# Attention scores of two units issued head by head on both row halves, with new step orders for three engines

## The chip, the cores and the metric

The kernel runs on one core of a Trainium2 chip. The metric is the device time of one execution in microseconds (us), as the median of several runs. The engines are TensorE (PE: matrix products and transposes, with its weight loads shown apart as PEld), VectorE (DVE), ScalarE (ACT), GpSimd (POOL) and SyncE (SP), which here only starts transfers.

## The reference

One decoder layer over 256 positions of width 1024. Cut to what matters here:

```
h  = x @ w_in                                   # three head groups share one projection
NSA: 8 heads (2 kv groups): selected, window and compressed branches, gated
     s = q k^T * scale ; p = softmax(s + mask) ; o = p v          ("sel", "win")
DSA: 4 heads share one k/v: the indexer picks 64 keys, same attention ("dsa")
MEM: 4 heads attend to 256 memory tokens                           ("mem")
x1 = LayerNorm(alpha * x + concat(o) @ w_out)
y  = PEER(x1): queries, top-16 x top-16 sub-keys, 128*128 experts, weighted sum
out = LayerNorm(alpha * x1 + y)
```

## The kernel before, in words

Everything up to x1 is called the front here; it ends about 176 us into the execution. Behind it come the PEER queries (to about 246 us), the experts' input products (to about 642 us, with the gates built beside them by GpSimd, VectorE and ScalarE) and the experts' output products.

The front's attention is cut into 20 units (`UNITS`, L132). A unit is a block of 128 query positions (t = 0 or 1), a kind (sel, win, dsa, mem), a kv group g and a few heads. Units 0 to 3 have four heads and 128 keys, units 4 and 5 two heads and 128 keys, units 6 to 19 two heads and 256 keys. Each unit goes through six steps on three engines:

- `scores(u)` (PE, L606): one product per head, of 64 rows (the head's width), into PSUM bank u % 2, one unit after the other. It waits until the bank's unit of before, u - 2, has been read by VectorE (for mem units: by ScalarE). All heads of a sel or win unit lie in one half of the array's rows: 0 to 63 for g = 0, 64 to 127 for g = 1. The heads of a dsa or mem unit too (even heads low, odd heads high).
- `maxima(u)` (DVE, L1325): adds the mask, copies the scores to SBUF and takes the row maximum.
- `exps(u)` (ACT, L951): the exponentials.
- `turn(u)` (PE, L634): transposes the probabilities into PSUM bank 2, which all turns and `turn_out` share.
- `save_turn(u)` (ACT, L962): copies them to SBUF.
- `outputs(u)` (PE, L643): products with v.

An fp32 product shows as two weight loads and two matmul records in the trace, a transpose as one.

Between these steps PE has other work: the projection and memory products, generators that `advance(work, n)` moves on by n products; `turn_later(q)` (the second block's tokens are transposed through bank 3, each waiting for the copy of the one before, `save_tokens`); `index_scores` and `index_later` (the indexer, 32 rows a product, neighbours in different quarters of the rows); `compress_hidden`, `compress_kv`, `cmp_scores`, `cmp_turn`, `cmp_out` (the compressed branch, all in bank 3); `turn_out` and `mix` (the output projection, `mix(0)` and `mix(1)`, 16 products of 512 columns each).

The order of the steps is written out by hand in loops over u, one for each engine (PE L740 to L820, ACT L1002 to L1058, DVE L1446 to L1514). Every engine works in that order; semaphores tie them together. `TURNS` (L141) lists the order in which bank 2 is used. SP's queue waits in the front for `pe_proj` (then loads w_out and five query weights), `pe_hid`, `idx_read` and `neg_ready` of the last dsa unit.

Of the kernel before, what the change touches and what calls it, by code (L numbers as in the profile page):

```python
# [15 lines left out]
P = 128  # L16
# [3 lines left out]
KD = D // P  # L20
# [40 lines left out]
DONE = [5, 8]  # L61
# [28 lines left out]
def constants():  # L90
# [8 lines left out]
    for at, half in ((0, 8), (8, 4)):  # L99
# [41 lines left out]
TURNS = ([("u", u) for u in range(16)] + [("o", 0, 0), ("u", 16), ("o", 0, 1)]  # L141
         + [("u", u) for u in range(17, NU)] + [("o", 1, 0), ("o", 1, 1)]
# [4 lines left out]
def peer_layer_kernel(nc, x, xT, memT, positions, w_tok, w_memq, w_memk, w_memv, w1k, w1v, w2k, w2v, peT,  # L147
                      w_out, ln1, wq, subk, uT, pv, ln2, consts, out):
    with ExitStack() as ctx:
# [309 lines left out]
        def _(pe):  # L459
# [146 lines left out]
            def scores(u):  # L606
                t, k, g, heads = UNITS[u]
                w = width(t, k)
                if u == 0:
                    pe.wait_ge(relu_done, 4)  # L610
                elif k == "mem":
                    pe.wait_ge(mem_saved, 4)
                elif u == FIRST1:
                    pe.wait_ge(tr_saved, 6)
                if u >= 2:
                    if UNITS[u - 2][1] == "mem":
                        pe.wait_ge(exp_done, u - 1)
                    else:
                        pe.wait_ge(neg_ready, u - 1)
                q0, q1 = t * P, (t + 1) * P  # L620
                for i, j in enumerate(heads):
                    if k in ("sel", "win"):
                        r = slice(64 * g, 64 * g + 64)
                        ops = (TT[r, NQ + j, q0:q1], TT[r, KS if k == "sel" else KW, 0:w])
                    elif k == "dsa":
                        r = slice(64 * (j % 2), 64 * (j % 2) + 64)
                        ops = (TT[r, DQ + j // 2, q0:q1], TT[r, KDD, 0:w])
                    else:
                        r = slice(64 * (j % 2), 64 * (j % 2) + 64)
                        ops = (mq[r, 0, j // 2, q0:q1], mq[r, 1, j // 2, :])  # L630
                    last = mm(ps[:, u % 2, i * w:(i + 1) * w], *ops, i == 0, True)
                last.then_inc(pe_s, 1)
# [110 lines left out]
            filler = chain(project(DONE[0], DONE[1]), memory(0), memory(1))  # L743
            advance(filler, 7)
            turn_tokens()
            advance(filler, 4)
            index_scores()
            advance(filler, 3)
            scores(0)
            scores(1)  # L750
            advance(filler, 6)
            for u in range(FIRST1):
                if u + 2 < FIRST1:
                    scores(u + 2)
                turn(u)
                if u < 4:
                    advance(filler, 4)
                elif u == 4:
                    turn_later(0)
                    advance(filler, 2)  # L760
                    turn_later(1)
                    advance(filler, 2)
                else:
                    turn_later(2)
                    scores(6)
                    advance(filler, KD)
                    turn_later(3)
                    scores(7)
                outputs(u)

            mix0 = mix(0)
            hidden = compress_hidden()
            keys = chain(memory(2), memory(3))
            values = chain(memory(4), memory(5))
            for u in range(FIRST1, NU):
                if u + 2 < NU:
                    scores(u + 2)
                turn(u)
                if u == 6:
                    index_later(0)  # L780
                if u == 7:
                    index_later(1)
                if u in (8, 9):
                    for _ in range(KD):
                        advance(hidden, 2)
                        advance(keys, 1)
                if 10 <= u <= 13:
                    advance(values, 4)
                if u == 14:
                    cmp_turn(0)  # L790
                if u == 15:
                    cmp_out(0)
                if u == 16:
                    turn_out(0, 1)
                    advance(mix0, 6)
                if u == 17:
                    advance(mix0, 4)
                if u == 18:
                    cmp_turn(1)
                    advance(mix0, 3)  # L800
                if u == 19:
                    cmp_out(1)
                    advance(mix0, 3)
                outputs(u)
                if u == 10:
                    compress_kv()
                if u == 12:
                    cmp_scores(0)
                if u == 15:
                    turn_out(0, 0)  # L810
                if u == 16:
                    cmp_scores(1)

            turn_out(1, 0)
            mix1 = mix(1)
            advance(mix1, KD)
# [79 lines left out]
        def _(act):  # L896
# [107 lines left out]
            for q in range(4):  # L1004
                save_tokens(0, q)
            save_projection(1, 1)
            for i in range(4):
                index_relu(0, i)
            exps(0)
            save_projection(1, 2)  # L1010
            exps(1)
            for u in range(FIRST1):
                save_turn(u)
                if u < 4:
                    exps(u + 2)
                if u == 0:
                    save_projection(1, 3)
                elif u == 3:
                    save_memory(0)
                elif u == 4:  # L1020
                    save_tokens(1, 0)
                    save_tokens(1, 1)
                elif u == 5:
                    save_tokens(1, 2)
                    save_memory(1)
                    save_tokens(1, 3)
                    exps(6)
                    exps(7)
            for u in range(FIRST1, NU):
                save_turn(u)  # L1030
                if u == 6:
                    index_relu(1, 0)
                    index_relu(1, 1)
                if u == 7:
                    index_relu(1, 2)
                    index_relu(1, 3)
                if u + 2 < NU:
                    exps(u + 2)
                if u in (8, 9):
                    save_memory(u - 6)  # L1040
                if u in (11, 13):
                    save_memory(4 + (u == 13))
                if u == 9:
                    compress_gelu()
                if u == 12:
                    cmp_exp(0)
                if u == 14:
                    save_cmp(0)
                if u == 15:
                    save_out_turn(0, 0)  # L1050
                if u == 16:
                    save_out_turn(0, 1)
                    cmp_exp(1)
                if u == 18:
                    save_cmp(1)
# [103 lines left out]
        def _(dve):  # L1159
# [288 lines left out]
            index_sum(0)  # L1448
            maxima(0)
# [3 lines left out]
            for u in range(FIRST1):  # L1453
                if u + 2 < FIRST1:
                    maxima(u + 2)
                if u < 2:
                    for _ in range(3):
                        index_round(0)
                if u == 1:
                    index_bias(0)  # L1460
                    weights(0, "sel")
                    scale_selected(0)
                if u == 2:
                    rope(1)
                if u == 3:
                    weights(0, "win")
                    add_window(0)
                if u == 5:
                    maxima(6)
                    maxima(7)  # L1470
            for u in range(FIRST1, NU):
                if u == 13:
                    index_bias(1)
                if u + 2 < NU:
                    maxima(u + 2)
                if u == 6:
                    compress_input()
                if u == 7:
                    index_sum(1)
                if u == 11:  # L1480
                    compress_save()
                if 8 <= u <= 11:
                    index_round(1)
                    index_round(1)
                if u == 9:
                    weights(1, "sel")
                    scale_selected(1)
                if u == 12:
                    cmp_shift(0)
                    cmp_probs(0)  # L1490
                if u == 13:
                    weights(1, "win")
                    add_window(1)
                if u == 15:
                    add_compressed(0)
                    weights(0, "mem")
                    scale_pair(0)
# [245 lines left out]
```

## Time and profile before

| | |
|---|---|
| Runs | 1016.32, 1017.05, 1017.16 us; median 1017.05 |
| Profiled execution | 1016.7 us, span of its instructions 1014.9 us |
| Granted TensorE clock | 0.998 of full speed |
| Busy share of the span | PE 98%, weight loads 86%, DVE 74%, ACT 51%, POOL 28% |
| Chain that ended last | PE 70%, POOL 27%, DVE 2%, ACT 1% |

The busy share counts an engine as busy while any of its instructions runs, so a PE at 98% may still leave part of its rows unused. The chain is followed back from the last instruction; what it passes through is what set the end. The trace names lines of helpers: all products have line L461, `turn` L640, `turn_later` L540, `turn_out` L680, `cmp_turn` L595, `turn_x1` L709.

### The profile page before, as it was taken

To read this page: it belongs to the slowest core of one execution; us is meant where nothing else is said; L and a number is where in the kernel's file an instruction comes from. 1 tells how busy PE (TensorE), PEld (TensorE's weight loads), DVE (VectorE), ACT (ScalarE), POOL (GpSimd) and SP (SyncE) were. 2 spreads that over 40 slices of the span, in tenths; PEclk is the share of its full clock that TensorE was granted. 3 is DMA by queue.
4 is the path that set the end of the run, shared out by engine and by line. 5 is a ranking of instruction groups with operands and counts; after the bars stand their busy time and mean duration, and the time that the engine had idled before them with its cause. 6 is when DMAs were issued, how large, how long until landed. Compare 5 with 4: busy or idle time off the path is not lost.

```text
span 1014.9 us, 17475 instructions
## 1 busy us (share of the span) xinstructions
PE 994.6 (98%) x6258; PEld 869.4 (86%) x6258; DVE 749.5 (74%) x1864; ACT 518.3 (51%) x1099; POOL 287.7 (28%) x363
## 2 busy tenths in 40 slices
PE   9999999999999999999999999999999999999996
PEld 3468865999999999999999999988888888888885
DVE  1166453788989778889999999766666666666668
ACT  1245432233444678888888878634334334334341
POOL 1000000000000089999999999300000000000000
PEclk9999999999999999999999999999999999999999
DMA  9733200683555544444444444575555555555551
GB/s 330 322 145 126 84 22 0 206 312 130 185 187 188 179 155 167 164 149 167 158 156 166 150 155 154 203 254 190 198 193 189 198 194 189 196 196 187 197 176 42
DMA packets 48757, 176.52 MB, mean 174 GB/s; under 512 B 5136, under 2 KB 6176, under 8 KB 47520
## 3 DMA queue, kind: packets, MB, share of 16 engines
q1 hardware_dynamic: 48272, 173.82, 49.3%
q0 software_dynamic: 400, 1.58, 0.4%
q8 instruction: 51, 0.84, 0.3%
q14 instruction: 34, 0.28, 0.1%
HBM read 174.33 MB, written 1.05 MB: 173 GB/s over the span
## 4 chain that ended last, share of the span: by engine, by line
PE 70%; POOL 27%; DVE 2%; ACT 1%; issue 0%; DVEq 0%
PE ps L461 68%; POOL hot L447 18%; POOL pair L443 9%; PE ps L640 1%; DVE xs L1694 0%; DVE xs L1688 0%; DVE arena L1682 0%; DVE xs L1679 0%; PE ps L680 0%; PE ps L540 0%; ACT hi L1000 0%; PE ps L709 0%; PE ps L529 0%; DVE lo L1420 0%; DVE hi L1420 0%
## 5 line engine op out<-in xcount | busy, mean ns | idle before, releaser
L461 PE MATMUL ps<-x1hl,hi 128*128 128x256 f32 x2248 | 373.2, 283 | 0.9 <-DVE lo L1420 0.9
L461 PEld LDWEIGHTS ps<-x1hl,hi 128*128 128x128 f32 x2248 | 329.8, 192 | 1.1 <-DVE lo L1420 1.1
L461 PE MATMUL ps<-hi,ahl 128*128 128x512 f32 x992 | 265.3, 389 | 0.0
L1128 ACT CAST hi<-slab 128x1024 fp32r<-128x1024 f32 x128 | 135.1, 1055 | 204.8 <-PE ps L461 204.6
L461 PE MATMUL ps<-x1hl,lo 128*128 128x256 f32 x824 | 233.1, 283 | 0.0
L461 PEld LDWEIGHTS ps<-hi,ahl 128*128 128x128 f32 x992 | 186.0, 188 | 38.8
L443 POOL TENSOR_SCALAR pair<-slab 128x128 fp32r<-128x128 f32 x128 | 93.8, 744 | 353.9 <-DVE slab L1597 353.7
L447 POOL TENSOR_SCALAR hot<-slab 128x128 fp32r<-128x128 f32 x224 | 192.4, 874 | 0.0
L461 PEld LDWEIGHTS ps<-x1hl,lo 128*128 128x128 f32 x824 | 158.1, 192 | 0.0
L1638 DVE TENSOR_TENSOR lo<-slab,hi 128x1024 fp32r<-128x1024 f32 x128 | 156.0, 1219 | 0.0
L461 PE MATMUL ps<-lo,ahl 128*128 128x512 f32 x496 | 152.7, 389 | 0.0
L1420 DVE TENSOR_TENSOR lo<-slab,hi 128x1024 fp32r<-128x1024 f32 x103 | 130.0, 1263 | 25.4 <-ACT hi L1000 25.3
L1000 ACT CAST hi<-slab 128x1024 fp32r<-128x1024 f32 x128 | 133.4, 1042 | 0.0
L461 PE MATMUL ps<-arena 128*128 128x128 f32 (+6 forms) x806 | 112.4, 294 | 1.9 <-DVE arena L1171 1.4
L1650 DVE CAST ahl<-arena 128x256 fp32r<-128x256 f32 x124 | 36.5, 295 | 102.4 <-PE ps L461 102.4
L461 PEld LDWEIGHTS ps<-arena 128*128 128x128 f32 (+2 forms) x806 | 98.4, 192 | 13.6 <-issue 8.2
L461 PEld LDWEIGHTS ps<-lo,ahl 128*128 128x128 f32 x496 | 93.1, 188 | 19.3
L461 PE MATMUL ps<-arena,slab 128*128 128x512 f32 (+2 forms) x256 | 91.8, 503 | 1.4 <-ACT slab L972 1.4
L461 PEld LDWEIGHTS ps<-arena,slab 128*128 128x128 f32 x256 | 45.1, 191 | 43.1 <-issue 39.8
L1605 DVE TENSOR_SCALAR pair<-slab 128x128 fp32r<-128x128 f32 x256 | 77.9, 364 | 0.0
L1079 ACT ACTIVATE arena<-ps 128x256 f32<-128x256 f32 (+41 forms) x123 | 37.8, 308 | 57.1 <-PE ps L461 57.1
L1652 DVE TENSOR_TENSOR ahl<-arena,ahl 128x256 fp32r<-128x256 f32 x124 | 52.8, 426 | 4.2
(197 smaller groups left out, 846.4 us busy)
## 6 DMA issues: line engine op xcount, KB each, us to landing
slab<-in_uT SPq DMA_DIRECT2D x128, 512.0 KB, 3.2
slab<-in_pv SPq DMA_DIRECT2D x128, 512.0 KB, 3.2
arena<-in_wq SPq DMA_DIRECT2D x32, 512.0 KB, 5.5
arena<-in_w_tok SPq DMA_DIRECT2D x2, 2048.0 KB, 16.3
arena<-in_w_out SPq DMA_DIRECT2D x1, 4096.0 KB, 13.4
arena<-in_w_tok SPq DMA_DIRECT2D x4, 512.0 KB, 8.2
arena<-in_w_tok SPq DMA_DIRECT2D x1, 1792.0 KB, 19.0
slab<-in_xT SPq DMA_DIRECT2D x4, 256.0 KB, 7.3
```

Of the source, the lines that this page charges most:

```text
L443: ins = nc.gpsimd.tensor_scalar(pair[:, g % 2, q, 1, :], iota, tbl[:, 4 * g + q, 0:1], None, ALU.is_equal)
L447: ins = nc.gpsimd.tensor_scalar(hot2[:, g % 2, q, :], iota, tbl[:, 4 * g + q, 1:2], None, ALU.is_equal)
L461: return nc.tensor.matmul(o, lhsT, rhs, start=start, stop=stop, skip_group_check=True)
L640: last = nc.tensor.transpose(ps[:, 2, b * P:(b + 1) * P], xb[u % 3][:, b * P:(b + 1) * P], ident)
L1000: nc.scalar.copy(hi[:, c % UH, :], u_raw(c)).then_inc(u_hi, 1)
L1079: ins = nc.scalar.activation(arena[:, c * S + n:(c + 1) * S], ps[:, c % 2, n:S], ACT.Gelu)
L1128: nc.scalar.copy(hi[:, v_hi_slot(c), :], raw[:, v_slot(c), :]).then_inc(v_hi, 1)
L1420: v.tensor_tensor(u_rest_of(c), u_raw(c), hi[:, c % UH, :].bitcast(F32), ALU.subtract).then_inc(u_lo, 1)
L1605: ins = v.tensor_scalar(pair[:, g % 2, q, part, :], iota, tbl[:, 4 * g + q, 0:1], tbl[:, 4 * g + q, 2 + part:3 + part], ALU.is_equal, ALU. ...
L1638: v.tensor_tensor(lo[:, v_slot(c), :], raw[:, v_slot(c), :], hi[:, v_hi_slot(c), :].bitcast(F32), ALU.subtract).then_inc(v_lo, 1)
L1650: v.tensor_copy(o[:, 0, :], a).then_inc(a_hi, 1)
L1652: v.tensor_tensor(o[:, 1, :], a, o[:, 0, :].bitcast(F32), ALU.subtract).then_inc(a_lo, 1)
```

## The change

`scores(u0)` now issues two units, u0 and u0 + 1, after waiting for the banks of both. It sorts their products by head number and then by unit, so that neighbours lie in different halves of the rows and in different banks. In the second block the sel and win units are ordered so that the two kv groups alternate. The loops of the three engines are replaced by lists of steps in a new order.

```diff
-         + [(1, kind, g, hs) for kind in ("sel", "win") for g in range(2) for hs in PAIRS]
+         + [(1, kind, g, hs) for kind in ("sel", "win") for hs in PAIRS for g in range(2)]
...
-            def scores(u):
-                t, k, g, heads = UNITS[u]
+            def scores(u0):
+                jobs = []
+                for u in (u0, u0 + 1):
+                    t, k, g, heads = UNITS[u]
...
+                        jobs.append((i, u - u0, ps[:, u % 2, i * w:(i + 1) * w], ops))
+                for i, odd, o, ops in sorted(jobs, key=lambda job: job[:2]):
+                    last = mm(o, *ops, i == 0, True)
+                    if i == len(UNITS[u0 + odd][3]) - 1:
+                        last.then_inc(pe_s, 1)
```

TensorE's new order, cut:

```diff
+            filler = chain(project(DONE[0], DONE[1]), *map(memory, range(6)))
...
+            advance(filler, 4)
+            scores(0)
+            advance(filler, 4)
+            scores(2)
+            turn(0)
...
+            turn_later(1)
+            advance(filler, 1)
+            turn(5)
+            turn_later(2)
+            turn_later(3)
+            scores(6)
+            outputs(4)
+            outputs(5)
+            scores(8)
+            turn(6)
+            index_later(0)
...
+            turn(8)
+            advance(hidden, 16)
+            outputs(8)
...
+            scores(14)
+            compress_kv()
+            turn(12)
+            advance(filler, 4)
+            cmp_scores(0)
...
+            scores(16)
+            outputs(13)
+            turn(14)
+            outputs(14)
+            cmp_turn(0)
+            turn(15)
+            cmp_out(0)
+            outputs(15)
+            turn_out(0, 0)
+            scores(18)
+            turn_out(0, 1)
+            advance(mix0, 4)
+            turn(16)
...
+            outputs(19)
+            advance(mix0, 1)
             turn_out(1, 0)
-            mix1 = mix(1)
-            advance(mix1, KD)
+            advance(mix0, 1)
+            advance(mix1, 8)
             turn_out(1, 1)
             advance(mix1, 4)
             turn_x1(0)
```

ScalarE's new order, cut to the parts that the text below speaks of:

```diff
+            save_turn(4)
+            save_tokens(1, 1)
+            save_tokens(1, 2)
+            save_turn(5)
...
+            exps(15)
+            save_turn(13)
+            save_turn(14)
+            save_memory(5)
+            exps(16)
+            save_cmp(0)
+            save_turn(15)
```

VectorE's, likewise:

```diff
+            maxima(6)
+            maxima(7)
+            compress_input()
+            maxima(8)
+            maxima(9)
...
+            maxima(14)
+            compress_save()
+            index_bias(1)
+            maxima(15)
+            cmp_shift(0)
+            cmp_probs(0)
```

`TURNS` changes in one place: both `turn_out` of the first block now stand between the turns of unit 15 and unit 16.

## Rows read from the trace of the kernel before

**Rows 1.** Busy time by stretch: us; PE, PEld, DVE, ACT, POOL (count); clock; DMA

```profile
46.50:176.30 129.80, 127.14 (x690) 92.90 (x689) 64.57 (x269) 54.16 (x159) 0.00 (x0) 1.00 0.19 74
```

**Rows 2.** Timeline, PE, two adjoining heads' blocks of 128 keys: start, us, what, count

```profile
55.19 1.71 PE L461 MATMUL ps<-arena 64*128 64x128 f32 x16
56.83 1.98 PE L461 MATMUL ps<-arena,slab 128*128 128x512 f32 x4
...
61.75 1.16 PE L461 MATMUL ps<-arena 64*128 64x128 f32 x8
62.84 0.66 PE L640 MATMUL ps<-slab,arena 128*128 128x128 f32 x4
```

**Rows 3.** Timeline, PE, scores of unit 18 between two groups of transposes

```profile
138.04 0.66 PE L680 MATMUL ps<-slab 128*128 128x128 f32 x4
138.62 1.13 PE L461 MATMUL ps<-arena 64*128 64x256 f32 x4
```

**Rows 4.** Timeline, PE and PEld, `index_later(0)` between transposes and outputs

```profile
87.35 0.66 PE L640 MATMUL ps<-slab,arena 128*128 128x128 f32 x4
...
87.93 0.73 PEld L461 LDWEIGHTS ps<-arena 32*128 32x128 f32 x8 [0.17 <-issue]
89.00 0.19 PEld L461 LDWEIGHTS ps<-arena 128*128 128x128 f32 x1 [0.33 <-ACT arena L968]
```

**Rows 5.** Timeline, PE, the waits behind transposes; idle time in brackets

```profile
132.73 0.38 PE L595 MATMUL ps<-slab,arena 128*128 128x128 f32 x2
133.57 0.32 PE L461 MATMUL ps<-arena 128*128 128x64 f32 x1 [0.46 <-ACT arena L968]
...
139.68 0.66 PE L640 MATMUL ps<-slab,arena 128*128 128x128 f32 x4
141.10 0.63 PE L680 MATMUL ps<-slab 128*128 128x128 f32 x4 [0.77 <-ACT arena L968]
...
163.14 0.61 PE L680 MATMUL ps<-slab 128*128 128x128 f32 x4
164.52 0.67 PE L461 MATMUL ps<-arena,slab 128*128 128x512 f32 x1 [0.77 <-ACT slab L972]
```

**Rows 6.** Timeline, PE, hidden and key products in turn, then value products alone

```profile
95.33 0.53 PE L461 MATMUL ps<-arena,slab 128*128 128x30 f32 x4
96.21 0.53 PE L461 MATMUL ps<-arena,slab 128*128 128x30 f32 x4
...
114.35 1.89 PE L461 MATMUL ps<-slab 128*128 128x256 f32 x8
116.08 1.00 PE L461 MATMUL ps<-arena 128*128 128x64 f32 x8
```

**Rows 7.** Timeline, the copies, maxima and scores around a unit's hand-over

```profile
83.00 1.13 PE L461 MATMUL ps<-arena 64*128 64x256 f32 x4
...
84.17 0.42 DVE L1337 CUSTOM_DVE_ANT_0 arena<-ps,slab 128x256 f32<-128x256 f32 x1 [3.29 <-PE ps L461]
84.98 0.17 DVE L1341 TENSOR_SCALAR slab<-slab 128x2 f32<-128x2 f32 x1
...
119.83 0.16 DVE L1288 COPY slab<-ps 64x15 f32<-64x15 f32 x1
120.19 1.85 DVE L1293 COPY arena<-ps 32x64 f32<-32x64 f32 x8
...
132.41 0.37 ACT L912 COPY arena<-ps 128x256 f32<-128x256 f32 x1
...
138.73 0.59 ACT L972 COPY slab<-ps 128x512 f32<-128x512 f32 x1 [0.80 <-PE ps L680]
```

**Rows 8.** The chain in order of time, behind the front: start, us, what, count

```profile
246.16 107.03 PE ps L461 x890
...
358.32 1.27 POOL pair L443 x2
...
642.35 357.97 PE ps L461 x1636
```

More of the change, by code:

```diff
@@ L140 @@
 DSA1 = 16
-TURNS = ([("u", u) for u in range(16)] + [("o", 0, 0), ("u", 16), ("o", 0, 1)]
-         + [("u", u) for u in range(17, NU)] + [("o", 1, 0), ("o", 1, 1)]
+TURNS = ([("u", 0), ("u", 1), ("u", 2), ("u", 3), ("u", 4), ("u", 5), ("u", 6), ("u", 7),
[2 rows of a table added]
          + [("x", 0, 0), ("x", 0, 1), ("x", 1, 0), ("x", 1, 1)])
@@ L742, in _ @@
                 pass
-            filler = chain(project(DONE[0], DONE[1]), memory(0), memory(1))
+            filler = chain(project(DONE[0], DONE[1]), *map(memory, range(6)))
+            hidden = compress_hidden()
+            mix0, mix1 = mix(0), mix(1)
             advance(filler, 7)
             turn_tokens()
+            advance(filler, 3)
+            index_scores()
             advance(filler, 4)
-            index_scores()
-            advance(filler, 3)
-            scores(0)
-            scores(1)
@@ L751, in _ @@
-            advance(filler, 6)
[L752 to L812, printed above, removed]
@@ new lines, in _ @@
+            scores(0)
+            advance(filler, 4)
+            scores(2)
+            turn(0)
+            advance(filler, 6)
+            outputs(0)
+            turn(1)
+            advance(filler, 2)
+            turn(2)
+            advance(filler, 1)
+            outputs(1)
+            advance(filler, 2)
+            scores(4)
+            outputs(2)
+            advance(filler, 4)
+            turn(3)
+            advance(filler, 3)
+            outputs(3)
+            turn_later(0)
@@ new lines, in _ @@
+            turn(4)
+            advance(filler, 3)
+            turn_later(1)
+            advance(filler, 1)
+            turn(5)
[7 more added lines that the diff above has]
+            index_later(0)
+            outputs(6)
+            turn(7)
+            index_later(1)
+            scores(10)
+            outputs(7)
+            turn(8)
+            advance(hidden, 16)
@@ new lines, in _ @@
+            outputs(8)
+            advance(filler, 1)
+            advance(hidden, 4)
+            advance(filler, 3)
+            turn(9)
+            advance(filler, 8)
+            advance(hidden, 12)
+            advance(filler, 3)
+            outputs(9)
+            advance(filler, 1)
+            turn(10)
+            scores(12)
+            turn(11)
+            advance(filler, 6)
+            outputs(10)
+            outputs(11)
+            scores(14)
+            compress_kv()
+            turn(12)
@@ new lines, in _ @@
+            advance(filler, 4)
+            cmp_scores(0)
+            advance(filler, 4)
+            outputs(12)
+            advance(filler, 1)
+            turn(13)
+            advance(filler, 1)
+            scores(16)
[10 more added lines that the diff above has]
+            advance(mix0, 4)
@@ L814, in _ @@
+            turn(16)
+            advance(mix0, 2)
+            outputs(16)
+            cmp_scores(1)
+            turn(17)
+            advance(mix0, 6)
+            turn(18)
+            outputs(17)
+            cmp_turn(1)
+            advance(mix0, 1)
+            turn(19)
+            advance(mix0, 1)
+            cmp_out(1)
+            outputs(18)
+            outputs(19)
+            advance(mix0, 1)
             turn_out(1, 0)
-            mix1 = mix(1)
-            advance(mix1, KD)
+            advance(mix0, 1)
@@ L1003, in _ @@
                 save_projection(t, n)
-            for q in range(4):
-                save_tokens(0, q)
+            save_tokens(0, 0)
+            save_tokens(0, 1)
+            save_tokens(0, 2)
+            save_tokens(0, 3)
             save_projection(1, 1)
-            for i in range(4):
-                index_relu(0, i)
+            index_relu(0, 0)
+            index_relu(0, 1)
+            index_relu(0, 2)
+            index_relu(0, 3)
             exps(0)
             save_projection(1, 2)
+            save_turn(0)
@@ L1011, in _ @@
             exps(1)
[L1012 to L1055, printed above, removed]
+            exps(2)
@@ new lines, in _ @@
+            save_projection(1, 3)
+            save_turn(1)
+            save_turn(2)
+            exps(3)
+            exps(4)
+            save_turn(3)
+            exps(5)
+            save_tokens(1, 0)
+            save_turn(4)
+            save_tokens(1, 1)
+            save_tokens(1, 2)
+            save_turn(5)
+            save_memory(0)
+            save_memory(1)
+            save_tokens(1, 3)
+            exps(6)
+            exps(7)
+            save_turn(6)
+            index_relu(1, 0)
@@ new lines, in _ @@
+            index_relu(1, 1)
+            exps(8)
+            save_turn(7)
+            index_relu(1, 2)
+            index_relu(1, 3)
+            save_turn(8)
+            exps(9)
+            exps(10)
+            save_memory(2)
+            save_turn(9)
+            exps(11)
+            compress_gelu()
+            save_turn(10)
+            exps(12)
+            save_turn(11)
+            save_memory(3)
+            save_memory(4)
+            save_turn(12)
+            exps(13)
+            exps(14)
@@ L1056, in _ @@
+            cmp_exp(0)
+            exps(15)
[5 more added lines that the diff above has]
+            save_turn(15)
+            exps(17)
+            save_out_turn(0, 0)
+            save_out_turn(0, 1)
+            save_turn(16)
+            cmp_exp(1)
+            exps(18)
+            save_turn(17)
+            exps(19)
+            save_turn(18)
+            save_cmp(1)
+            save_turn(19)
             save_out_turn(1, 0)
@@ L1452, in _ @@
             index_round(0)
[L1453 to L1497, printed above, removed]
-                if u == 16:
-                    cmp_shift(1)
-                    cmp_probs(1)
-                if u == 19:
-                    add_compressed(1)
-                    weights(1, "mem")
-                    scale_pair(1)
-                    dve.wait_ge(l_x, 16)
-                    dve.wait_ge(l_ln1, 16)
-                    norm_sum(0)
-                    norm_centre(0)
-                    norm_scale(0)
@@ new lines, in _ @@
+            index_round(0)
+            maxima(2)
+            index_round(0)
+            index_round(0)
+            maxima(3)
+            index_round(0)
+            index_round(0)
+            weights(0, "sel")
+            scale_selected(0)
+            index_bias(0)
+            maxima(4)
+            maxima(5)
+            rope(1)
+            weights(0, "win")
+            add_window(0)
+            maxima(6)
[3 more added lines that the diff above has]
+            maxima(9)
@@ new lines, in _ @@
+            index_sum(1)
+            index_round(1)
+            maxima(10)
+            index_round(1)
+            index_round(1)
+            index_round(1)
+            maxima(11)
+            weights(1, "sel")
+            scale_selected(1)
+            maxima(12)
+            maxima(13)
+            index_round(1)
+            index_round(1)
+            index_round(1)
+            index_round(1)
+            maxima(14)
+            compress_save()
+            index_bias(1)
+            maxima(15)
@@ new lines, in _ @@
+            cmp_shift(0)
+            cmp_probs(0)
+            maxima(16)
+            weights(1, "win")
+            add_window(1)
+            maxima(17)
+            add_compressed(0)
+            weights(0, "mem")
+            scale_pair(0)
+            maxima(18)
+            maxima(19)
+            cmp_shift(1)
+            cmp_probs(1)
+            add_compressed(1)
+            weights(1, "mem")
+            scale_pair(1)
+            dve.wait_ge(l_x, 16)
+            dve.wait_ge(l_ln1, 16)
@@ L1511, in _ @@
+            norm_sum(0)
+            norm_centre(0)
+            norm_scale(0)
             dve.wait_ge(l_x, 32)
```

49 lines of the change are left out of this document (24 added, 25 removed), and 2 rows, old and new, of the table TURNS.

## The prediction

> **What bounds the kernel now.** I read the page's busy shares and its chain of waits first, then the busy times by stretch, then the timeline of the front. The chain is TensorE for 70% and GpSimd for 27%. GpSimd's part is one stretch that begins at 358.32 us, when the routing tables are there, and ends before 642.35; before it stands a piece of 107 us of TensorE alone, behind it one of 358 us [rows 8]. The change touches neither. It touches 48 to 176 us, and there the reader should see three things. TensorE is busy for 127.1 of 129.8 us at the full clock, while VectorE has 64.6 us and ScalarE 54.2 [rows 1]; so a microsecond less of TensorE's work is a microsecond less of time as long as the two others keep up. A busy TensorE still uses only half its rows in the scores, whose products have 64 rows [rows 2, 3]. And it stands still in a few places only, always for one copy by ScalarE behind a group of transposes [rows 5].
>
> No transfer holds the front: DMA engines are busy for 0.19 of it [rows 1].
>
> **What one unit's scores cost.** A small product or transpose starts 0.11 us after the one before (8 records of a 128-key unit and a change of shape take 61.75 to 62.84). Unit 18: four transposes start at 138.04 and are through at 138.48; the next transposes start at 139.68, so the unit cost 1.20 us (four records of 256 columns at 0.216 are 0.86; the rest is the start of the new shape and of the old one again) [rows 3, 5]. A four-head unit of the first block costs 1.24 in the same way (its 1.09, and 0.15 at the shape changes), a two-head one half its records, 0.79. Units 0 and 1 stand side by side: 55.19 to 56.83, and 0.09 before it, 1.73 together [rows 2].
>
> **What a pair costs.** No row shows 64-row heads issued in turn. The nearest is `index_later`, which issues 32-row products of the same 256 columns in turn: four transposes from 87.35, eight records, outputs at 89.00, thus 89.00 - 87.79 = 1.21 us for twice the records of unit 18 [rows 4]. That is a pair for the price of one unit. That halves of 64 rows do it too is seen where units 0 and 1 touch: 16 records at 0.11 would take 1.77 us, and they take 1.64, although only the last records of the one meet the first of the other [rows 2]. Bounds for a pair of 256 columns: 1.21 (full overlap) and 2.2 (none, but two shape changes fewer). I take 1.21, by its nearest row.
> - Seven pairs of units 6 to 19: 7 x 1.20 = 8.4 us less.
> - Units 2 and 3: 1.24 less. Units 4 and 5: 0.79. Units 0 and 1: 1.73 - 1.18 = 0.55.
> - Sum 11.0 us less TensorE work, and nothing of it lies beside other TensorE work.
>
> **What the new order takes away.** Three of the waits for a copy: 133.57 against 132.95 (0.62), 141.10 against 140.17 (0.93), 164.52 against 163.59 (0.93), 2.5 us in all [rows 5]. The last goes because one `mix` product of 0.86 us now stands behind `turn_out(1, 0)`; the wait behind `turn_out(1, 1)` stays. Key products no longer alternate with the hidden ones. A turn of both takes 96.21 - 95.33 = 0.88; apart, four small records at 0.11 and two wide ones at 0.216 (114.35 to 116.08 for eight) are 0.87 [rows 6]: nothing, between -0.3 and 0.3 over 16 turns.
>
> **What it adds: waits.** A copy of 512 columns starts 0.69 us behind the first of four transposes (138.04, 138.73) and takes 0.59 [rows 3, 7]; a consumer placed right behind the transposes stands 0.69 + 0.59 + 0.05 - 0.44 = 0.9 us. A unit's maxima start 1.17 us behind its first score record (83.00, 84.17) and take 0.98 (to 85.15) [rows 7]. Walking the new lists with these:
> - `turn_later(2)` and `(3)`: each needs the copy of the one before out of bank 3. Before (2) stand 0.11 + 0.43 + 0.22 of other work, wait 0.2; before (3) nothing, wait 0.85. Behind them queue all later PE steps.
> - `scores(8)` now needs the maxima of units 6 and 7, both of which start only when the pair is through: 1.17 + 0.98 + 0.9 + 0.05 = 3.1 us after the pair's start. Between stand the pair and two half-size outputs, 2.1 us: wait 1.0. At `scores(10)` two outputs-or-turn groups and both `index_later` hide it.
> - `cmp_scores(0)` needs `compress_save`, 2.2 us of VectorE (119.83 to 122.04) [rows 7] which now stands behind `maxima(14)`: done some 3.6 us after that pair's last record, against 3.2 us of TensorE work; wait 0.4.
> - `outputs(14)` directly behind `turn(14)` needs that copy and also `save_memory(5)`, 0.37 behind it [rows 7]: wait 1.15. Then `cmp_out(0)` needs `save_cmp(0)`, which ScalarE does after `exps(16)` (1.08): wait 0.2; `turn_out(0, 0)` 0.1.
>
> Together 3.9 us. Below, 1 us (the other engines run ahead by more than I put); above, 8 us, if each pair of the second half stands for one more row maximum, 0.9 x 4 more. Elsewhere I find cover: `scores(16)` needs the exponentials of unit 15 and gets them 0.7 us early by my count, the tightest; without that, each late microsecond there is one of time. ScalarE's `exps` and VectorE's index rounds move between units, at no cost by the idle time they have [rows 1]. SP's queue: the last projection product comes about 1 us earlier, and w_out with it, 60 us before its use; the load of x's second half still follows the last dsa maxima, which come earlier. GpSimd's queue has nothing in the front but the first loads.
>
> The x1 chain at the end keeps its form: behind the last copy the same four `mix` products hide root and scaling.
>
> **The sum.** 11.0 + 2.5 - 3.9 = 9.6 us; I take off 0.3 for small shape changes at steps that met a wide product before, and say 9.3. Behind the front everything is triggered by x1, by product counts and by routing tables, the waits of the 284 us of GpSimd too, so the whole moves earlier by that. The profiled execution took 1016.7 us (1014.9 of span and 1.8 around it), 0.35 under the median of the runs. 1016.7 - 9.3 = 1007.4, and 1007.7 on the median.
>
> **Rivals.**
> - *The halves overlap in part.* Where units 0 and 1 touch, the rows show a gain of 0.13 us and no more [rows 2]. If a pair of 64 rows saved half, 5.5: 5.5 + 2.5 - 3.9 = 4.1, 1012.9. Against it: `index_later`'s eight records in the time of four [rows 4]. Chance 0.06. Not at all, only the shape changes (ten of 0.24, 2.4 us): 1 us gained, 1016.0. Chance 0.03.
> - *The reading of the scores sets the pace, and it gets slower.* Banks 0 and 1 are the only ones for scores, and both are now filled at once, where before one was filled while the other was read. If nothing covered it, each of the nine later pairs would stand 3.1 - 1.2 = 1.9 us, 17 us, against 13.5 gained: 3.6 us slower, 1020.7. It decides from a mean wait of 1.5 us a pair. For it: the wait I find at `scores(8)`. Against it: VectorE is busy half of the front [rows 1], and every other pair has 3 us and more of TensorE work behind it. Chance 0.04. The Trainium skill says the same in its page TensorEngine Tiling (Array Packing), Performance Considerations: tiling speeds TensorE up but not the emptying of PSUM, which may become the bound. By that page the pair is worth less than its records; this case's rows show the emptying at 0.98 us a unit against 1.20 us of scores.
> - *The gain is given back behind the front.* Then 1017. For it only that GpSimd's 284 us stand in the chain; but they start with the tables, which come after x1 [rows 8]. Chance 0.03.
>
> **How the numbers follow.** My forecast has 0.84, with 1004.0 to 1011.0 from the waits (1 to 8 us) and the shape changes. The range takes a little of partial overlap: 1003.8 to 1011.2. What a measurement can tell from no change is about 0.2%, 2 us. Faster: forecast, partial overlap, and part of the rest, 0.92. Same: the gain given back and most of no overlap, 0.04. Slower 0.04.
>
> **What would show it.** In the trace after: a pair of 256 columns in one group of eight 64-row records over about 0.97 us, start to last end near 1.2; `turn_x1(0)` at about 167 instead of about 176 us; waits of about 1 us before `turn_later(3)`, `scores(8)` and `outputs(14)` and none over 0.5 elsewhere but the one before `mix(1)`'s second half; the stretch from x1 to the end as long as before within 1 us. It would be wrong if the eight records stretched to 1.7 us and more, if the waits of TensorE between 48 and 167 us summed to more than 8 us, or if GpSimd's stretch began less than 6 us earlier than 358.3.

## The result and the profile after

The changed kernel takes 1012.42 us (median of 8 runs, 1008.5 to 1013.62) against 1017.05; the ratio is 0.9948 (95% interval 0.9939 to 0.9956). Forecast were 1007.7 us and 1003.8 at the least, 1011.2 at the most: the direction was right, the size was not. The runs of the changed kernel lie 5 us apart where those of the kernel before lie within 1.7, and they go, but for the two fastest, with the mean clock granted to TensorE (its share of full speed over the span):

| mean granted clock | runs of the changed kernel, us |
|---|---|
| 0.998, 0.997 | 1009.75, 1008.5 |
| 0.995, 0.994 | 1011.38 (the profiled one), 1011.48 |
| 0.993 | 1013.36, 1013.41, 1013.44, 1013.62 |

Every profile of the study, the one of before too, has a low clock in its last few microseconds (here from 1005.35 us on), so 0.998 means that there was no other low stretch of any length.

The stretches of the profiled execution, against [rows 1]: first the front, then two pieces of it. Columns as there (us; busy time of PE, PEld, DVE, ACT, POOL; clock; DMA).

```profile
46.60:171.10 124.50, 120.81 (x689) 87.81 (x688) 64.61 (x269) 52.88 (x159) 0.00 (x0) 0.97 0.20 77
...
92.80:97.30 4.50, 4.50 (x43) 4.50 (x42) 4.15 (x16) 2.67 (x9) 0.00 (x0) 1.00 0.00 0
97.40:104.23 6.83, 6.83 (x24) 5.83 (x24) 2.23 (x11) 0.00 (x0) 0.00 (x0) 0.50 0.01 2
```

The front is 5.3 us shorter than the 129.8 of [rows 1], and its mean clock is 0.97. The clock was at 1.00 up to 97.40 us and at 0.50, its lower level of 1.2 GHz, from there to 104.23. Before it fell TensorE was busy for 4.50 of 4.50 us, but with small products: the run of 16 hidden products of 30 columns and the outputs of unit 8. The timeline of TensorE there (start, length, what, count):

```profile
96.41 1.08 PE L462 MATMUL ps<-arena 128*128 128x64 f32 x8
97.33 1.09 PE L462 MATMUL ps<-slab 128*128 128x256 f32 x2
98.21 1.75 PE L462 MATMUL ps<-arena,slab 128*128 128x30 f32 x8
99.78 2.91 PE L462 MATMUL ps<-slab 128*128 128x256 f32 x6
102.48 1.06 PE L646 MATMUL ps<-slab,arena 128*128 128x128 f32 x4
103.33 1.26 PE L462 MATMUL ps<-slab 128*128 128x256 f32 x3
```

From 97.33 to 103.33 are eight records of 256 columns and twelve small ones. At the full clock they take 8 x 0.216 + 12 x 0.11 = 3.05 us [rows 2, 6]; they took 6.00. The two records behind 103.33 are 0.43 us apart each and not 0.216, another 0.42. The fall cost 2.95 + 0.42 = 3.4 us, half of its 6.83.

A pair is as forecast, against [rows 3]: transposes from 112.54 (four at 0.11, through at 112.98), eight records, the next transposes at 114.13, thus 114.13 - 112.98 = 1.15 us for two units.

```profile
112.54 0.60 PE L646 MATMUL ps<-slab,arena 128*128 128x128 f32 x4
...
113.07 1.14 PE L462 MATMUL ps<-arena 64*128 64x256 f32 x8
114.13 0.44 PE L646 MATMUL ps<-slab,arena 128*128 128x128 f32 x2
```

And the waits stand where the walk put them. TensorE's timeline at `turn_later(3)`, `scores(8)`, `cmp_scores(0)` and `outputs(14)`, idle time and what ended it in brackets:

```profile
81.41 0.66 PE L541 MATMUL ps<-slab,ahl_raw 128*128 128x128 f32 x4 [0.68 <-ACT arena L954]
...
85.22 1.13 PE L462 MATMUL ps<-arena 64*128 64x256 f32 x8 [1.06 <-DVE slab L1397]
...
123.34 0.41 PE L462 MATMUL ps<-slab,arena 128*128 128x32 f32 x2 [0.18 <-DVE arena L1349]
...
132.00 1.08 PE L462 MATMUL ps<-arena 128*128 128x64 f32 x8 [1.04 <-ACT arena L948]
```

x1's transposes (L715) start at 171.10 (176.27 before). Behind them nothing changed: GpSimd's stretch begins at 353.11, 182.0 us behind x1 as before (and 5.2 us earlier than before, which is less than the 6 that the prediction asked for), and the last piece is 357.90 against 357.97 us [rows 8].

```profile
171.10 1.04 PE L715 MATMUL ps<-slab,xs 128*128 128x128 f32 x8
...
353.11 1.27 POOL pair L444 x2
...
637.00 357.90 PE ps L462 x1636
```

### The profile page after: what moved, and what is told of

It reads as the page before. It is cut to its first block, busy times and chain, and to the rows that moved or that the text cites. A ratio compares the mean times of both kernels' runs of the same rounds, so it can differ in the third digit from the quotient of the medians.

```text
span 1009.5 us, 17480 instructions
## 1 busy us (share of the span) xinstructions
PE 987.6 (98%) x6258; PEld 864.3 (86%) x6258; DVE 749.2 (74%) x1864; ACT 516.6 (51%) x1099; POOL 287.6 (28%) x363
## 4 chain that ended last, share of the span: by engine, by line
PE 69%; POOL 27%; DVE 2%; DMA 1%; ACT 1%; issue 0%; SPq 0%; DVEq 0%
PE ps L462 67%; POOL hot L448 18%; POOL pair L444 9%; PE ps L646 1%; DMA arena<-in_w_tok 1%; DVE xs L1753 0%; DVE xs L1747 0%; DVE arena L1741 0%; DVE xs L1738 0%; PE ps L541 0%; PE ps L686 0%; ACT hi L1036 0%; DVE arena L1349 0%; PE ps L530 0%; PE ps L715 0%
## 5 line engine op out<-in xcount | busy, mean ns | idle before, releaser
L1476 DVE TENSOR_TENSOR lo<-slab,hi 128x1024 fp32r<-128x1024 f32 x103 | 129.8, 1261 | 25.5 <-ACT hi L1036 25.4
L462 PE MATMUL ps<-arena 128*128 128x128 f32 (+5 forms) x806 | 101.7, 293 | 3.6 <-DVE arena L1227 1.4
L462 PEld LDWEIGHTS ps<-arena 128*128 128x128 f32 (+2 forms) x806 | 91.2, 192 | 14.3 <-issue 8.9
```

The costliest lines, as they stand in the source:

```text
L462: return nc.tensor.matmul(o, lhsT, rhs, start=start, stop=stop, skip_group_check=True)
L1476: v.tensor_tensor(u_rest_of(c), u_raw(c), hi[:, c % UH, :].bitcast(F32), ALU.subtract).then_inc(u_lo, 1)
```

## The experiments

The question was where 4.6 us came from instead of 9.3. Theory A: the granted clock falls behind the run of small products (the hidden products of 30 columns), and the rest is as forecast. Theory B: it falls through TensorE's waits, or by chance. A third question was whether the pairs give what they were priced at. Medians, ratios to the kernel before in the same set (1016.68 in the first, 1016.87 and 1017.12 in the two others), and where x1's transposes start in the profile:

| run | us (range) | ratio (95%) | clock of its runs | x1, us |
|---|---|---|---|---|
| changed kernel | 1012.42 (1008.5 to 1013.62) | 0.9948 (0.9939 to 0.9956) | 0.993 to 0.998 | 171.10 |
| e1_mixed | 1008.5 (1007.96 to 1010.58) | 0.9923 (0.9911 to 0.9936) | 0.996 to 0.998 | 167.57 |
| e2_apart | 1021.84 (1016.91 to 1023.65) | 1.0042 (1.0029 to 1.0055) | 0.990 to 0.997 | 179.79 |
| e3_pairs | 1012.37 (1011.13 to 1013.08) | 0.9952 (0.9939 to 0.9965) | 0.994 to 0.996 | 172.23 |
| e4_serial | 1012.6 (1010.23 to 1014.49) | 0.9958 (0.9946 to 0.997) | 0.993 to 0.998 | 172.38 |
| e5_filled | 1005.05 (1003.96 to 1005.32) | 0.9879 (0.9864 to 0.9894) | 0.997 to 0.998 | 163.97 |
| e6_same_half | 1026.45 (1026.08 to 1029.66) | 1.0091 (1.0076 to 1.0107) | 0.980 to 0.983 | 187.85 |
| e7_filled_apart | 1007.4 (1004.66 to 1008.4) | 0.9896 (0.9881 to 0.9911) | 0.993 to 0.998 | 167.41 |
| e8_runs_of_8 | 1016.96 (1016.29 to 1018.17) | 1.0 (0.9991 to 1.0009) | 0.996 to 0.998 | 176.65 |
| e9_singles | 1014.45 (1014.26 to 1016.28) | 0.9977 (0.9968 to 0.9986) | 0.996 to 0.998 | 173.75 |
| e10_turn_first | 1004.3 (1003.99 to 1004.84) | 0.9875 (0.986 to 0.989) | 0.996 to 0.998 | 164.07 |
| e11_filled_same_half | 1007.99 (1007.89 to 1009.66) | 0.9913 (0.9899 to 0.9926) | 0.996 to 0.998 | 167.54 |

**e1_mixed**

```diff
-            advance(hidden, 16)
+            mixed(4)            # four times advance(hidden, 2), advance(filler, 1)
             outputs(8)
-            advance(filler, 1)
-            advance(hidden, 4)
-            advance(filler, 3)
+            mixed(3)
             turn(9)
-            advance(filler, 8)
-            advance(hidden, 12)
-            advance(filler, 3)
+            mixed(9)
             outputs(9)
-            advance(filler, 1)
             turn(10)
```

> The changed kernel, with one difference: the 32 hidden products of 30 columns go two by two between the 16 key products of 256 columns again, as in the kernel before, in place of runs of 16, 4 and 12. Theory A (the gain is lost to the granted clock, which falls to half right behind a run of small products): the clock stays at 1.00 through the whole front, no profile and no run shows the 6 us at 0.51 that the changed kernel has behind 97.3 us, the times lie close together, near 1012.4 less the loss of 3 to 5 us, 1008.0 (1007.3 to 1009.0). Theory B (the clock falls because TensorE stood still for 1.3 us at 83.9 and 0.95 us at 80.5, or by chance from run to run, whatever the products are): the waits are all still there, so the clock still falls in most runs; 1010 to 1013 with the same spread of 5 us.

1008.5 us, three of five runs at 1008.0 to 1008.5. The stretch in which the changed kernel's clock fell is at the full clock:

```profile
92.80:107.20 14.40, 14.40 (x104) 13.61 (x103) 6.34 (x26) 4.51 (x15) 0.00 (x0) 1.00 0.01 1
```

x1 starts 3.5 us earlier, and the fall had cost 3.4. The waits are all still there, so they did not make the clock fall in the changed kernel. Two runs (1009.3, 1010.58) stay high; only the second has a lower mean clock, 0.996, and neither has a trace.

**e2_apart**, on the kernel before:

```diff
-                    for _ in range(KD):
-                        advance(hidden, 2)
-                        advance(keys, 1)
+                    advance(hidden, 2 * KD)
+                    advance(keys, KD)
```

> The kernel before, with one difference: at units 8 and 9 sixteen hidden products of 30 columns are issued in one run and then eight key products, in place of two and one in turn. Scores are single, the order is otherwise the old one, no new wait. Theory A: the granted clock falls to half behind one run of hidden products or both, in some runs or in all, for some 6 us each time; slower than before by 2 to 6 us in those runs, median 1019 to 1022. Theory B (waits, or chance): the clock stays at 1.00, time as before within 0.5 us, 1017.

5 us slower than before, in eight of nine runs 1019.8 us or more; the ninth (1016.91, clock 0.997) is as before. One edit that moves nothing but small products apart from wide ones makes the clock fall in a kernel with single scores and no new wait. The profile has one fall, from 107.72 to 114.55, which begins within the second run (105.00 to 109.21); x1 is 3.5 us later than before, half of the 6.83 us again:

```profile
93.00:107.00 14.00, 14.00 (x99) 12.68 (x99) 8.08 (x27) 5.72 (x17) 0.00 (x0) 1.00 0.00 1
107.00:115.50 8.50, 8.50 (x33) 7.33 (x33) 0.87 (x5) 0.00 (x0) 0.00 (x0) 0.60 0.60 240
```

A is shown, in both directions. Chance keeps a part: by their time and clock two of the changed kernel's eight runs and one of these nine had no fall. **e8_runs_of_8** asks whether the length of the run counts (`advance(hidden, KD)`, `advance(keys, KD // 2)`, twice):

> The kernel before with the hidden products in runs of 8 and the key products in runs of 4 between them. Theory A: half the length of e2_apart's runs is averaged with wide products on both sides; the clock stays at 1.00 in all or nearly all runs, 1017 within 0.6 us. If it falls as in e2_apart (1020 to 1023), even a run of 0.9 us is too long. Theory B (chance) expects the same spread for this, e2_apart and the kernel before, which e2_apart already speaks against.

1016.96, as before, in eleven runs, and no fall in the profile. The products are those of e2_apart, so what makes the difference is the length of the run. A run of eight takes 1.7 us here (95.71 to 97.41), not the 0.9 that I had written, and one of sixteen 3.5.

**e3_pairs**: `scores` and `UNITS` of the changed kernel in the old loops, called at even u.

> The kernel before with the pairs alone: scores of two units issued head by head in turn at every even unit, the second block's units in the changed kernel's sequence, all other steps in the old order. My theory: the pairs take 11.0 us off TensorE's work, old waits (2.5 us) stay or grow, and new ones behind the pairs cost 1 to 4 us; hidden and key products still alternate, so the clock stays at 1.00: 1007 to 1011, with x1's transposes 6 to 10 us earlier than 176.3. Rival (halves of 64 rows overlap in part): a pair group of 256 columns takes 1.7 us and more, and the time is 1012 or above. Rival (reading the scores sets the pace): waits of 1.9 us at most pairs, 1017 and above.

1012.37: a miss, slower than the 1007 to 1011 that I expected, and the clock was not spared. The pair itself is not the reason: its eight records and the change of shape take 1.07 us (83.86 to 84.93), as in the changed kernel. In the old order the pair of units 16 and 17 needs ScalarE's exponentials of unit 15; TensorE stands 2.4 us for them, and the clock falls behind that:

```profile
126.81 1.24 PE L461 MATMUL ps<-arena 64*128 64x256 f32 x8 [2.43 <-ACT arena L961]
```

```profile
123.00:126.00 3.00, 1.38 (x10) 0.97 (x8) 2.69 (x12) 0.57 (x2) 0.00 (x0) 1.00 0.00 0
126.00:133.50 7.50, 6.44 (x29) 5.45 (x30) 3.47 (x18) 3.63 (x13) 0.00 (x0) 0.61 0.22 71
```

So a fall can also stand behind a wait (from 127.71 to 134.54), as B has it, only that was not the changed kernel's. No run took this wait away, so that it was the cause is argued and not shown. Pairs without new orders give about as much as the whole change, each with a fall in its profile.

**e4_serial**

```diff
-                for i, odd, o, ops in sorted(jobs, key=lambda job: job[:2]):
+                for i, odd, o, ops in sorted(jobs, key=lambda job: (job[1], job[0])):
```

> The changed kernel with its pairs undone inside: the same waits, the same two units at once and the same order of steps, but all heads of the first unit are issued before those of the second, so that neighbours lie in the same half of the rows. My theory (full overlap of the halves is what the pair gives): a 256-column group takes about 1.8 us and not 1.2 (less where the first unit's last records meet the second's), 7 x 0.75 + 0.9 + 0.3 + 0.9 = 7.3 us more TensorE work, some of it inside the waits for VectorE at the next pair (up to 1 us): 5.5 to 7.5 us slower than the changed kernel on equal clocks, so 1014 to 1020 with the fall of the clock as often as there. Rival (order of heads does nothing, the gain came from fewer shape changes and moved steps): within 1 us of the changed kernel.

A miss: x1 is 1.3 us later than in the changed kernel, with one fall in either profile, where I had put 5.5 to 7.5. The 256-column group takes the same 1.14 us although the first unit's four records are all issued first; only the groups of four heads are longer, 60.53 to 62.17 against 59.84 to 60.93 in the changed kernel. There are two such groups, 1.1 us of the 1.3.

```profile
60.53 1.71 PE L462 MATMUL ps<-arena 64*128 64x128 f32 x16
62.17 0.33 PE L646 MATMUL ps<-slab,arena 128*128 128x128 f32 x1
...
114.33 1.14 PE L462 MATMUL ps<-arena 64*128 64x256 f32 x8
```

**e6_same_half**

```diff
-         + [(1, kind, g, hs) for kind in ("sel", "win") for hs in PAIRS for g in range(2)]
+         + [(1, kind, g, hs) for kind in ("sel", "win") for g in range(2) for hs in PAIRS]
```

> The changed kernel with the second block's sel and win units in the old sequence, so that the pairs of units 6 to 13 lie in one half of the rows; pairing, waits and steps are the same, and the pairs of dsa and mem units still use both halves. Theory A (what counts is that two adjoining units lie in different halves, not that heads alternate): the four groups at 82, 85, 90 and 113 us take eight records at 0.216, 2.1 us from the group before to the group behind instead of 1.2, 3.4 us more TensorE work in all, a part of it (up to 1 us) inside waits: 2.5 to 3.5 us slower than the changed kernel on equal clocks (1011 to 1013 without a fall of the clock, 1014 to 1017 with). Rival (two units in one group are cheap through fewer shape changes alone): within 1 us of the changed kernel.

1026.45 us: slower than the kernel before, and a miss by 9 us, since I had expected 1017 at the most. A group of two units in one half takes 1.92 us (128.96 to 130.88), as expected; what I had not expected is a clock that is low for 30.7 us, from 89.89 to 120.61:

```profile
128.96 1.99 PE L462 MATMUL ps<-arena 64*128 64x256 f32 x8
130.88 0.33 PE L646 MATMUL ps<-slab,arena 128*128 128x128 f32 x1
```

```profile
84.48:89.89 5.41, 4.78 (x25) 3.80 (x24) 3.46 (x14) 3.34 (x11) 0.00 (x0) 1.00 0.40 161
89.89:104.25 14.36, 14.36 (x54) 10.61 (x53) 9.15 (x31) 4.31 (x10) 0.00 (x0) 0.50 0.00 1
104.25:120.61 16.36, 16.36 (x66) 15.17 (x66) 2.62 (x12) 2.56 (x9) 0.00 (x0) 0.50 0.00 1
```

The run of small products begins only at 104.25, so it did not start this fall. Before it stood two groups in one half of the rows, and waits of 0.68 and 0.64 us. The changed kernel has waits of 0.68 and 1.06 us there and groups in both halves, and its clock held until 97.40. What kept the clock down for so long is open. (This profile, at 1029.66 the slowest of the four runs, has one more low stretch, from 7.97 to 11.38 us; its front begins 2.5 us later.)

**e5_filled**, on e1_mixed: `scores(6)` between `turn_later(2)` and `(3)`, `index_later(0)` ahead of `scores(8)`, and

```diff
             scores(16)
-            outputs(13)
             turn(14)
-            outputs(14)
+            outputs(13)
             cmp_turn(0)
+            outputs(14)
...
-            advance(mix1, 8)
+            advance(mix1, 7)
             turn_out(1, 1)
-            advance(mix1, 4)
+            advance(mix1, 5)
```

with ScalarE's `save_memory(5)` ahead of `save_turn(14)` and `save_cmp(0)` ahead of `exps(16)`.

> e1_mixed with its waits filled: scores(6) between turn_later(2) and (3), index_later(0) before scores(8), turn(14) before outputs(13) and save_memory(5) before save_turn(14), save_cmp(0) before exps(16), turn_out(1, 1) one mix product earlier. Theory A (TensorE's own work and its waits are the front's time): the waits of 0.84, 1.2, 1.2, 0.2 and 0.84 us in e1_mixed go and 0.3 to 0.8 us of them come back as smaller ones, x1's transposes 3 to 4 us earlier than the 167.6 us of e1_mixed, 1004.6 us (1004.0 to 1005.6), and with fewer stands of TensorE the falls of the granted clock that some runs of e1_mixed still have (1009.3 and 1010.58 against 1008.0) become rarer. Rival (the later stretches take it back, or VectorE and ScalarE become the bound): 1007 to 1008.5.

1005.05 us, all four runs within 1.4 us. TensorE's waits between 46 and 164 us, by releaser (us in total, times, longest), are down to two; in the changed kernel, up to x1, there were five that sum to 3.7.

```profile
PE ps L462 <- ACT arena L1004: 0.7, 1, 0.7
PE ps L462 <- DVE arena L1349: 0.2, 1, 0.2
```

**e7_filled_apart**: e5_filled with the runs of 16, 4 and 12 of the changed kernel.

> e5_filled with the hidden products in runs of 16, 4 and 12 again. Theory A (the run of small products lets the clock fall): the clock falls to half for 6.8 us behind 93 us in most runs though the waits of 0.9 and 1.3 us before it are gone; 1007 to 1010, 3 to 5 us slower than e5_filled. Theory B (it is the waits): no fall, within 0.5 us of e5_filled.

1007.4: three of four runs have a clock of 0.993 or 0.994 and take 1007.3 to 1008.4, the fourth (0.998) takes 1004.66 as e5_filled does. The one wait left before the run is of 0.67 us, at 86.68, and e5_filled has it too. The clock falls all the same, from 95.45 to 102.28, right behind the run of sixteen (91.67 to 95.16); the clock column below averages over more than the fall:

```profile
88.70:95.60 6.90, 6.90 (x62) 6.19 (x58) 6.07 (x19) 4.11 (x12) 0.00 (x0) 0.99 0.00 0
95.60:110.00 14.40, 14.40 (x73) 13.01 (x74) 2.79 (x13) 3.03 (x7) 0.00 (x0) 0.77 0.05 9
```

**e9_singles**, on e5_filled: `for u in (u0,)` in `scores`, and `scores(u0 + 1)` one step of TensorE behind each `scores(u0)`.

> e5_filled with single scores: each unit of a pair is issued by itself, the second one step of TensorE later than the first, all else as in e5_filled. My theory (a pair costs what one unit cost, so ten pairs save 11.0 us of TensorE work): x1's transposes about 11 us later than in e5_filled, less 0 to 1 us that now lies inside waits: 1014.5 to 1016.5 at a clock that stays at 1.00. Rival (the pair itself is worth half of that, the rest came from the order): 1009 to 1011.

1014.45, 9.4 us more than e5_filled; x1 at 173.75, 9.8 us later, at an equal clock. From the first token transposes to x1, e9_singles first and then e5_filled:

```profile
46.43:173.75 127.32, 127.21 (x689) 91.78 (x688) 64.97 (x269) 53.03 (x159) 0.00 (x0) 1.00 0.19 75
```

```profile
46.63:163.97 117.34, 116.46 (x690) 84.77 (x688) 64.59 (x269) 52.94 (x159) 0.00 (x0) 1.00 0.21 82
```

TensorE is busy for 127.21 against 116.46 us, so ten pairs save 10.75 us of its work; 0.8 of that comes back as waits, which e9_singles does not have, and the first transposes of e5_filled stand 0.2 later.

**e10_turn_first**: `turn(6)` ahead of `scores(8)` in e5_filled.

> e5_filled with turn(6) ahead of scores(8), so that the pair stands between unit 6's transposes and its outputs. The wait of 0.84 us before outputs(6) goes: 1004.2 (1003.6 to 1004.8) against 1005.05 of e5_filled. Rival (turn(6) then waits for the exponentials of unit 6, or the next maxima come later and take it back): no change, 1005.0 within 0.4.

The time is as expected, the reason is not. The wait of 0.7 us went and one of 0.5 us before `turn(6)` came, as the rival had it. x1 starts 0.1 us later; from the first token transposes, which its profile has 0.3 us later, it is 0.2 us earlier. The rest of the difference is GpSimd's stretch. From its start to the start of TensorE's last piece it took 283.5 us here and 284.7 in e5_filled's profile, and in the others anything from 283.6 to 285.4. The two are not told apart.

**e11_filled_same_half**: e5_filled with the unit sequence of e6_same_half.

> e5_filled with the second block's sel and win units in the old sequence (pairs of units 6 to 13 in one half of the rows). In e6_same_half the clock was at half for 30.7 us behind 85 us, after two such groups with waits of 0.95 and 0.8 us around them and before a run of small products. Theory A1 (it took the waits or the run of small products beside the half-used rows): here, with waits filled and the products mixed, the clock stays at 1.00 and only the overlap is lost: 3.5 us more, 1008 to 1009.5. Theory A2 (two units in one half of the rows next to each other are enough): the clock falls here too, 1012 or above.

1007.99: x1 is 3.57 us later than in e5_filled, the lost overlap of four groups, and the clock holds, with one wait of 0.67 us at 88.46 among the groups:

```profile
80.00:120.00 40.00, 39.30 (x263) 33.90 (x262) 22.16 (x82) 18.78 (x52) 0.00 (x0) 1.00 0.25 98
```

## Why the prediction was wrong

- **The step that failed** is the one on the hidden and key products: "Key products no longer alternate with the hidden ones ... nothing". In TensorE's work it is nothing: e8_runs_of_8, whose clock holds, needs 129.8 us from the first token transposes to x1, as before. But the run of small products lets the clock fall to half for 6.83 us, which costs 3.4 us in the profile. The four runs at 0.993 are 2 us slower still; by their mean clock they had some 4 us more at the lower level (0.002 of 1010 us at half the clock; an estimate, none has a trace). The sum took every duration at the clock of [rows 1], and no rival asked what the new order does to it. Shown by e1_mixed (taking the run out), e2_apart (putting it in) and e7_filled_apart.
- **What bounds the front** held. TensorE's work and waits are its time, as long as the clock is the same; e5_filled and e11_filled_same_half came out within 0.6 us of expectations made by that rule alone.
- **The pairs** hold in mechanism: two units for 1.15 us. Their term was good: ten pairs save 10.75 us of TensorE's work (e9_singles against e5_filled) against 11.0 forecast, of which 9.8 reach x1. The reading of [rows 2] behind the rival of partial overlap was too low: a unit alone takes 1.09 us, two in a row without overlap 1.09 + 1.09 - 0.20 = 1.98 (they share one change of shape), and they take 1.64, a gain of 0.34 and not 0.13.
- **Head by head** is only a small part of it. I had counted on heads issued in turn; e4_serial shows that for units of two heads putting two units of different halves next to each other is enough, and that the alternation matters for four heads, 0.55 us a group.
- **The waits**: 3.9 us forecast. The starts in the profile give 0.2 and 0.84 at `turn_later`, 1.2 at `scores(8)`, 0.3 at `cmp_scores(0)`, 1.2 at `outputs(14)`, 0.2 each at `cmp_out(0)` and `turn_out(0, 0)`: 4.2 us. The three old waits went.
- **Nothing is given back behind x1**: 182.0 us from x1 to GpSimd's first one-hot in every profile of the study.
- Without the fall x1 would start at 171.10 - 3.4 = 167.7, 8.6 us earlier than before against 9.3 forecast (of the 0.7 between, 0.3 are waits and 0.25 the pairs); e1_mixed, whose clock holds, has it at 167.57, and its median lies 8.2 us under its kernel before. The changed kernel's runs at 1008.5 and 1009.75 are in the forecast range, and they are two of eight.

The best version is e5_filled or e10_turn_first, 1005.05 and 1004.3 us, 1.2% under the kernel before.

## What to carry to other kernels

Small products between wide ones cost no more here than gathered; gathered in runs of sixteen (3.5 us) they let the granted clock fall in most executions, for 3.4 us each time, and in runs of eight (1.7 us) they did not. So read the granted clock of every stretch that a new order touches, and take a spread of times that goes with the mean clock as the sign of it. Price a pair of half-row products as one of them (1.15 against 1.20 us here), put the two next to each other in different row halves, and then look for what must be read before the next pair.

## What the runs showed of the hardware

- The clock fell to half while the profile shows TensorE busy all the time (4.50 of 4.50 us). The Trainium skill's page TensorE: Matmul & The Clock Gate says in Part 1, What's actually happening, that the gate goes by how busy the engine has been. The trace agrees only if busy is not what the profile calls busy; what the gate counts in its place no run here shows.
- A fall lasted 6.83 us in each of the five profiles that have one of this kind (changed kernel, e2_apart, e3_pairs, e4_serial, e7_filled_apart).
- The clock also fell behind a wait of 2.4 us (e3_pairs), and for 30.7 us behind two groups of pairs in one half of the rows with waits of 0.68 and 0.64 us (e6_same_half). Such pairs with one wait of 0.67 us, and the waits with pairs in both halves, left it at 1.00 (e11_filled_same_half; the changed kernel up to 97.40 us).
- Products of the two row halves overlap across the order of issue: in e4_serial eight records of two units take the time of four though the first unit's come first. The same page, in Part 3, The mechanism, has products start strictly in program order. The traces disagree, and the measurement decides; [rows 2] speak against it too, with 1.64 us for two units that would take 1.98 in that order.
- GpSimd's stretch of one-hots varies by 1.9 us from profile to profile with the same instructions. That is the floor for telling two versions apart by one run each.
